# The first tiles of an eight-core decoder layer: order of the angle tables, the row and weight loads, and two tiles' projections

### Which function is being tuned?

```python
h = rms_norm(x, norm_gain[l])
proj = h @ w_in[l]
...
k = partial_rope(rms_norm(b_k.reshape(bsz, s, B_KV_HEADS, B_HEAD_DIM), k_norm_gain), positions)
v = b_v.reshape(bsz, s, B_KV_HEADS, B_HEAD_DIM)
...
ik = partial_rope(layer_norm(i_k, idx_k_ln_gain, idx_k_ln_bias)[:, :, None, :], positions)[:, :, 0]
```

### Which lines change?

The two loads `rows` and `cols` are issued ahead of the first tile of x, `pow2` behind the fourth, on a semaphore of its own. VectorE makes the angles before it scales the first tile, and ScalarE's Sin moves with them. The third tile of x is asked for when the k weights have landed, the fourth when the ik weights have. GpSimd issues the weight loads ahead of the constants. TensorE transposes tiles 0 and 1, makes the keys of both, and then, when v has landed, the values of tile 0, the transposes of tile 2 and the values of tile 1. ScalarE takes the squares of tiles 2, 3 and 4 in other places of its order. No arithmetic is changed.

```diff
--- before.py
+++ after.py
@@ -116,6 +116,7 @@
         self.POOL = self.counter("pool_done")
         self.STAGE = self.counter("stage_done")
         self.CONST = self.counter("const_in", 16)
+        self.POW = self.counter("pow_in", 16)
         self.GAIN = self.counter("gain_in", 16)
         self.X = [self.counter(f"x{i}_in", 16) for i in range(4)]
         self.POS = self.counter("pos_in", 16)
@@ -393,8 +394,7 @@
 
     def sp_const(self, e):
         e.dma_start(out=self.rows, in_=self.rows_d).then_inc(self.CONST.mark("rows"), 16)
-        e.dma_start(out=self.cols, in_=self.cols_d).then_inc(self.CONST.mark("cols"), 16)
-        e.dma_start(out=self.pow2, in_=self.pow2_d).then_inc(self.CONST.mark("all"), 16)
+        e.dma_start(out=self.cols, in_=self.cols_d).then_inc(self.CONST.mark("all"), 16)
 
     def dve_const(self, e):
         e.memset(self.ones, 1.0).then_inc(self.DVE.mark("const", 0), 1)
@@ -422,17 +422,18 @@
         return None if self.own(t) or t < 4 or t >= 32 else self.PE.at("k", "v", t - 4)
 
     def sp_kv(self, e):
+        self.sp_const(e)
         for t in range(32):
             if t == 2:
 
+                e.wait_ge(*self.WKV[0].at("k"))
+            if t == 3:
                 e.wait_ge(*self.WKV[1].at("ik"))
-            if t == 3:
-                e.wait_ge(*self.WKV[2].at("v"))
             if t >= 4:
                 e.wait_ge(*self.DVE.at("k", "xs", t - 4))
             e.dma_start(out=self.x[t % 4], in_=self.xall[t * 128:(t + 1) * 128, :]).then_inc(self.X[t % 4].mark("k", t), 16)
-            if t == 0:
-                self.sp_const(e)
+            if t == 3:
+                e.dma_start(out=self.pow2, in_=self.pow2_d).then_inc(self.POW.mark("all"), 16)
 
         for t in (32, 33):
             e.wait_ge(*self.DVE.at("k", "xs", t - 4))
@@ -465,22 +466,32 @@
     def pe_kv(self, e):
         e.wait_ge(*self.DVE.at("const", "all"))
         self.pe_tr(e, 0)
-        for t in range(32):
+        self.pe_tr(e, 1)
+        e.wait_ge(*self.WKV[0].at("k"))
+        e.wait_ge(*self.WKV[1].at("ik"))
+        self.pe_k(e, 0)
+        self.pe_k(e, 1)
+        e.wait_ge(*self.WKV[2].at("v"))
+        self.pe_v(e, 0)
+        self.pe_tr(e, 2)
+        self.pe_v(e, 1)
+        for t in range(2, 32):
             if t + 1 < 32:
                 self.pe_tr(e, t + 1)
             if t % 4 == 3 and t >= 7:
                 self.pe_ktr(e, (t - 7) // 4)
-            if t == 0:
-                e.wait_ge(*self.WKV[0].at("k"))
-                e.wait_ge(*self.WKV[1].at("ik"))
-            e.wait_ge(*self.ACT.at("k", "hT", t))
-            e.wait_ge(*self.DVE.at("k", "hT", t))
-            h = self.h_of(t)
-            n = 336 if self.own(t) else 320
-            self.pe_proj(e, ("k", "k", t), (self.DVE, "k", "ikn", t), lambda k: h[:, k, :], lambda k: self.wkv[:, k, 0:n], n=n)
-            if t == 0:
-                e.wait_ge(*self.WKV[2].at("v"))
-            self.pe_proj(e, ("k", "v", t), (self.ACT, "k", "V", t), lambda k: h[:, k, :], lambda k: self.wkv[:, k, 336:592], n=256)
+            self.pe_k(e, t)
+            self.pe_v(e, t)
+
+    def pe_k(self, e, t):
+        e.wait_ge(*self.ACT.at("k", "hT", t))
+        e.wait_ge(*self.DVE.at("k", "hT", t))
+        h, n = self.h_of(t), 336 if self.own(t) else 320
+        self.pe_proj(e, ("k", "k", t), (self.DVE, "k", "ikn", t), lambda k: h[:, k, :], lambda k: self.wkv[:, k, 0:n], n=n)
+
+    def pe_v(self, e, t):
+        h = self.h_of(t)
+        self.pe_proj(e, ("k", "v", t), (self.ACT, "k", "V", t), lambda k: h[:, k, :], lambda k: self.wkv[:, k, 336:592], n=256)
 
     def pe_ktr(self, e, g):
         b, before = self.banks.take(("k", "ktr", g), (self.DVE, "k", "kT", g))
@@ -552,26 +563,34 @@
     def act_kv(self, e):
         e.dma_start(out=self.posi, in_=self.pos_d).then_inc(self.POS.mark("all"), 16)
         e.dma_start(out=self.gain, in_=self.gbc_d).then_inc(self.GAIN.mark("k"), 16)
+        self.act_sq(e, 0)
         e.wait_ge(*self.CONST.at("all"))
-        for t in range(2):
-            self.act_sq(e, t)
-            self.act_sd(e, t)
-        self.act_hT(e, 0)
+        self.act_sd(e, 0)
         for which, tab in ((0, self.sin24), (1, self.cos24)):
             e.wait_ge(*self.DVE.at("k", "ang", which))
             e.activation(out=tab, in_=self.trig[3 + which], func=AF.Sin).then_inc(self.ACT.mark("k", "trig", which), 1)
-        self.act_sq(e, 2)
-        self.act_sd(e, 2)
+        self.act_hT(e, 0)
+        self.act_sq(e, 1)
+        self.act_sd(e, 1)
         for t in range(33):
             if t >= 1:
                 self.act_keys(e, t - 1)
             if t + 1 < 32:
                 self.act_hT(e, t + 1)
-            if t + 3 < 32:
+            if t == 0:
+                self.act_sq(e, 2)
+                self.act_sd(e, 2)
+            if t == 1:
+                self.act_sq(e, 3)
+                self.act_sd(e, 3)
+            if 2 <= t < 29:
                 self.act_sq(e, t + 3)
                 self.act_sd(e, t + 3)
             if t >= 1:
                 self.act_ksd(e, t - 1)
+            if t == 1:
+                self.act_sq(e, 4)
+                self.act_sd(e, 4)
             if t % 4 == 3 and t >= 7:
                 self.act_ikT(e, (t - 7) // 4)
 
@@ -647,10 +666,10 @@
         e.tensor_copy(out=self.kT[:, :, g * 512:(g + 1) * 512], in_=pb.rearrange("p (h s) -> p h s", h=2)).then_inc(self.DVE.mark("k", "kT", g), 1)
 
     def dve_kv(self, e):
+        self.dve_trig(e)
         self.dve_xs(e, 0)
+        self.dve_hT(e, 0)
         self.dve_xs(e, 1)
-        self.dve_hT(e, 0)
-        self.dve_trig(e)
         for t in range(33):
             if t + 1 < 32:
                 self.dve_hT(e, t + 1)
@@ -791,6 +810,7 @@
         e.activation(out=self.qst[u % 4], in_=pb[:, 0:512].rearrange("p (c t) -> p c t", c=4), func=AF.Copy).then_inc(self.ACT.mark("q", "T", u), 1)
 
     def dve_q(self, e):
+        e.wait_ge(*self.POW.at("all"))
         e.tensor_scalar(out=self.gqs, in0=self.row(R_GQ), scalar1=float(128 ** -0.5), scalar2=None, op0=ALU.mult).then_inc(self.DVE.mark("gqs"), 1)
         for u in range(2, 34):
             if u == 2:
@@ -1942,8 +1962,8 @@
         self.dve_out(e)
 
     def gpsimd_program(self, e):
+        self.pool_wkv(e)
         self.pool_const(e)
-        self.pool_wkv(e)
         self.pool_kv(e)
         self.pool_q(e)
         self.stage_end(e, 1)
```

### What does the profiler show before the change?

How to read it: one execution, slowest core, us unless ns; L and a number is a source line. 1 busy time by engine, 2 the same in 40 slices (tenths; PEclk the granted TensorE clock), 3 DMA queues, 4 the chain that set the end, 5 groups by cost and what they waited for, 6 DMA issues and landing times.

```text
span 1792.7 us, 30788 instructions; the slowest of 8 cores (1781.4 to 1792.7 us)
## 1 busy us (share of the span) xinstructions
PE 1657.3 (92%) x9922; PEld 834.1 (47%) x10080; DVE 892.2 (50%) x1397; ACT 897.5 (50%) x1533; POOL 391.3 (22%) x526
## 2 busy tenths in 40 slices
PE   3999999888999888988899999999999999999999
PEld 2777654334444334343355454444444444444444
DVE  3888533278997959859679601242511112121111
ACT  3888534577777777787787274674310010101000
POOL 0244564311110122201000101015432222222100
PEclk8999999999999999999999999999999999999999
DMA  9656985688924242113320755536255647484482
GB/s 191 221 192 203 197 129 95 101 101 109 140 38 54 31 54 31 26 32 55 58 31 13 108 96 120 81 48 106 43 99 83 105 71 118 71 147 100 107 193 77
DMA packets 181608, 173.66 MB, mean 97 GB/s; under 512 B 24272, under 2 KB 166864, under 8 KB 176848
## 3 DMA queue, kind: packets, MB, share of 16 engines
q0 software_dynamic: 130416, 94.87, 38.6%
q1 hardware_dynamic: 46144, 67.36, 12.6%
q10 hardware_dynamic: 4896, 9.46, 1.4%
HBM read 248.17 MB, written 18.35 MB: 149 GB/s over the span
## 4 chain that ended last, share of the span: by engine, by line
PE 76%; DVE 8%; issue 6%; DMA 5%; ACT 4%; POOL 1%; DVEq 0%; ACTq 0%; POOLq 0%; SPq 0%
PE ps L375 43%; PE ps L1069 13%; PE ps L1154 4%; DVE junkb L1233 3%; PE ps L1258 3%; PE ps L1272 3%; PE ps L1256 3%; PE ps L1172 2%; DMA wkv<-w_in 2%; DVE xs L608 1%; DMA wbr<-w_m 1%; PE ps L462 1%; ACT relu L1187 1%; DMA wf<-w_in 1%; ACT P L1290 1%
## 5 line engine op out<-in xcount | busy, mean ns | idle before, releaser
L1233 DVE TENSOR_SCALAR_CACHE_REDUCE junkb<-S,bis 128x512 uint8<-128x512 f32 (+7 forms) x160 | 417.0, 2606 | 0.0
L375 PE MATMUL ps<-hT,wl 128*128 128x512 bf16 x1510 | 342.9, 379 | 3.5 <-DVE accm L1864 1.1
L1187 ACT ACTIVATE relu<-ps 128x1024 bf16<-128x1024 f32 x288 | 279.7, 1021 | 97.2 <-PE ps L1154 96.6
L1069 PE MATMUL ps<-hT,wf 128*128 128x512 bf16 x1231 | 302.5, 384 | 20.1 <-ACT relu L1187 5.7
L375 PEld LDWEIGHTS ps<-hT,wl 128*128 128x128 bf16 x1536 | 150.0, 98 | 183.0 <-issue 3.4
L1837 ACT ACTIVATE sg<-ps 128x512 f32<-128x512 f32 x64 | 38.2, 597 | 331.4 <-PE ps L375 322.2
L1069 PEld LDWEIGHTS ps<-hT,wf 128*128 128x128 bf16 x1280 | 112.0, 98 | 175.4 <-issue 80.4
L1864 DVE TENSOR_TENSOR sg<-ps,sg 128x512 f32<-128x512 f32 x64 | 44.3, 692 | 282.6 <-PE ps L375 260.9
L1290 ACT ACTIVATE P<-ps 128x512 bf16<-128x512 f32 x288 | 160.7, 605 | 9.7 <-PE ps L1272 0.2
L1154 PE MATMUL ps<-ikT,iqb 64*128 64x512 bf16 x576 | 97.2, 409 | 24.9 <-issue 12.0
L1272 PEld LDWEIGHTS ps<-Vt,P 128*128 128x128 bf16 x1152 | 86.5, 98 | 64.1 <-issue 5.5
(11 more groups left out here) (208 smaller groups left out, 2043.8 us busy)
## 6 DMA issues: line engine op xcount, KB each, us to landing
x<-xall SPq DMA_DIRECT2D x32, 1024.0 KB, 5.9
wl<-w_in POOLq DMA_DIRECT2D x14, 2048.0 KB, 20.4
wf<-w_in POOLq DMA_DIRECT2D x24, 1024.0 KB, 10.5
wq<-w_in POOLq DMA_DIRECT2D x4, 2048.0 KB, 25.7
wf<-w_mkv POOLq DMA_DIRECT2D x8, 1024.0 KB, 11.1
wl<-w_out POOLq DMA_DIRECT2D x4, 2048.0 KB, 17.9
xo<-xown SPq DMA_DIRECT2D x32, 256.0 KB, 7.4
y<-ot ACTq DMA_DIRECT2D x32, 256.0 KB, 4.2
```

The costliest lines, as they stand in the source:

```text
L375: i = e.matmul(self.bank(b)[:, 0:n], lhsT=lhs(k), rhs=rhs(k), start=(k == 0), stop=(k == kc - 1))
L1069: i = e.matmul(b, lhsT=w[:, k, wc:wc + 128], rhs=self.hT[:, k, hs], start=(k == 0), stop=(k == 15))
L1187: e.activation(out=self.relu_of(i, n), in_=self.psum[:, b0:b0 + 2, :], func=AF.Relu).then_inc(self.ACT.mark("relu", i, n), 1)
L1233: e.tensor_scalar(out=self.junkb[:, 0:nk], in0=Sv, scalar1=mid, scalar2=0.5 - TOPK, op0=ALU.is_ge, op1=ALU.add, accum_out=cnt).then_inc(DV ...
```

### How long did it take before?

| what | value |
|---|---|
| timed runs of the kernel before | 1797.43, 1800.6, 1988.65 us; median 1800.6 us |
| span of the profiled execution, slowest core (core 0) | 1792.7 us |
| spans of all cores in it | 1781.4 to 1792.7 us |
| TensorE busy | 1657.3 us, 92% of the span |
| VectorE, ScalarE, GpSimd busy | 892.2, 897.5, 391.3 us |
| mean traffic of the DMA queues | 97 GB/s, 173.66 MB |

### What was expected?

The prediction took the start to be bound by memory waits and the rest, from about 60 us, by a busy TensorE. A net gain of about 1 us at the start gave 1798.5 us, within 1792 and 1805 us.

### Faster or slower?

Run time went up by 0.78%.

The changed kernel is slower: 1812.62 us median (1810.45 to 1816.27, 4 runs) against 1800.56 us (1797.43 to 1988.65), ratio 1.0078 with a 95% interval of 1.0058 to 1.0097. One run of the kernel before, of 1988.65 us, was disturbed and is not in the ratio. The profiled execution took 1816.27 us, its slowest core spans 1814.7 us. It is the longest of the four runs of the changed kernel, and the profiled one before, 1797.43 us, the shortest of its kernel, so the spans of the two profiles lie further apart than the times.

What follows compares the result with a forecast made beforehand.

Steps and rivals of the forecast that it cites:

- the start waits for memory and that a loss there stays to the end: Before about 60 us the kernel waits for loads; afterwards TensorE is busy 115.8 of 120 us, so early differences stay.
- v would land at about 39 us: At the start, the v weights, sharing DMA engines with x tiles but issued 1 us sooner, land at about 39 us.
- The price per tile that was assumed: In the start's loads, one 1 MB tile of x costs 4.7 us at that stretch's 224 GB/s.
- The strongest way to a slower kernel: At the start, three tiles of x hold v back to 43 us; the start ends 4 us later, about 1804 us.
- the fifth tile's transposes come some 17 us behind v: On TensorE at the start, they begin at about 55 to 56 us, where they began at 56.3 us.
- the second tile's keys fill TensorE's idle time: At the start, these keys move ahead of v, into time in which TensorE sat idle for 5.1 us.
- the angles were hidden and moving them wins nothing: The angles leave the middle of the first tiles, but were hidden behind the weights; no gain was counted.
- the keys might keep TensorE at its higher clock: At the start, the gain becomes 2 us instead of about 1 us if the keys hold TensorE's higher clock.

### Why was the prediction wrong?

The forecast was 1798.5 us within 1792 to 1805 us, a gain of about 1 us; measured were 1812.62 us, ratio 1.0078 (1.0058 to 1.0097). The main cause is that asking for the fourth tile of x before the v weights have landed lets four more 1 MB tiles onto the DMA engines beside v, which then lands 14 us later: the first values begin at 50.9 us where they began at 36.4 us. With the old waits put back into the changed kernel, v came at 38.1 us and the time was that of the kernel before, ratio 1.0010 (0.9999 to 1.0020); with nothing but the early requests put into the kernel before it was 1.0045 (1.0026 to 1.0063). The rest of the loss is the new order of TensorE and ScalarE, which cannot use the tiles that then lie ready.

- **That the start waits for memory and that a loss there stays to the end** was right. The fifth tile's transposes moved by 14.5 us (55.6 to 70.1 us, median of the cores) and the time by 12 to 14 us.
- **That v would land at about 39 us** is the step that failed. The prediction saw that the fourth, fifth and sixth tile would share the DMA engines with v and charged v with the better part of one of them. The trace shows five tiles beside v (5.27 MB, where it was one tile, 1.05 MB), the seventh among them, since the third tile gives its buffer back while v is still under way. v ended last: on the slowest core no packet of x moves after 49.9 us, and the last ones of v do until 50.5 us. Each tile let in cost 3.0 to 3.3 us: v stood at 38.1 us with one tile beside it, at 41.1 us with two (the fifth tile made to wait for v) and at 50.9 us with five. The price per tile that was assumed, 4.7 us from the mean rate of the stretch, was too high. The count was too low: less than one tile was charged, where four came in beyond the one that had been there before. The 1.7 us between 36.4 and 38.1 us stay unexplained. The queues' rows show what v waits for: from 28 to 50.8 us the engines were full (68.2% x, 29.5% weights), and x's share is 3.1 us of all 16 engines for each tile, the price that the runs show. The weights moved 0.73 MB in 1435 packets, 0.5 KB each; a tile of x is 1.05 MB in 144 packets, 7.3 KB each. The Trainium skill, page "DMA: Bandwidth & Descriptors", section on queues, rings and completion order, says that a DMA engine takes turns between its queues a packet at a time. The trace agrees in that both queues move at once from 28 us to the end of x, though the weights had been asked for some 24 us ahead of the fourth tile. In the kernel with the early requests alone the profile counts 1560 packets of weights beside 720 of x from 27.5 to 50.8 us, so it does not show turns of one to one in packets as it counts them.
- **The strongest way to a slower kernel**, three tiles holding v back to 43 us and 1804 us in the end, named the right mechanism with too small a size: v was at 50.9 us.
- **That the fifth tile's transposes come some 17 us behind v** was short by 2 us; they came 19.2 us behind it. The two causes that were named are there: the squares of the fourth tile behind the first values, and the third tile's values waiting for the bank of the second tile's keys (1.1 to 2.7 us). What was missed is what this means when v is late. Four tiles of x lay ready at 50.8 us, and the old order uses them (14.5 us behind v with the early requests alone), the new one does not. With the old order of TensorE and ScalarE put back into the changed kernel the ratio fell from 1.0078 to 1.0044 (1.0028 to 1.0060). So of the loss about 8 us are the early requests and about 6 us the order that could not use what they brought. The split is rough, since the two intervals touch; the traces show it more clearly, 19.2 us behind v against 14.6 us. Without the early requests the new order cost 2.0 us there.
- **That the second tile's keys fill TensorE's idle time** was right and worth nothing. They ran ahead of v, and TensorE then stood still for 4.6 us and 2.3 us behind it. With the old requests and the new order the wait for v was 1.2 us on a core, where it had been 5.1 us, and the fifth tile's transposes were not sooner but 3.6 us later (59.2 against 55.6 us, median).
- **That the angles were hidden and moving them wins nothing** fits what the runs can resolve, some 3 us: with the angles, the constants and the weights' issue moved and the rest of the order old, the ratio (1.0044) was that of the early requests alone (1.0045).
- **That the keys might keep TensorE at its higher clock, for 1 us more** did not come about in the changed kernel: TensorE stood still from about 37 us on, its granted clock is at half (1.2 GHz) from 44 to 50.8 us, and the first values took 3.40 us where the second tile's took 1.91 us. With the old requests it did come about: the clock is at full (2.4 GHz) from 37.7 to 39.6 us on core 0, where the kernel before stood at half, and the first values took 1.91 us instead of 3.57 us. The time was no better for it, as the waits behind them remained.

### What carries over to other kernels?

A wait that holds back a large load until a smaller, needed one has landed is a reservation of the DMA engines. Before moving it forward, count every request that stands behind it in the same queue and whose buffer is free or will become free meanwhile; each of them goes ahead too. If a load must be asked for sooner, put a wait on the next one: with that the ratio fell from 1.0078 to 1.0025. And work taken forward into idle time wins only if the chain behind it does not wait for something else, so look at which buffer or bank and which neighbour on the other engines the moved work now stands behind.

### What did the runs show of the hardware?

In these runs a weight load of 0.5 KB packets landed later by about the time that each load of x beside it takes on all 16 DMA engines: 3.0 to 3.3 us for each 1.05 MB tile, 320 to 350 GB/s, and 3.1 us by the engines' busy time, though the weights were asked for at 4.0 us and the fourth tile at 27.7 us. To be asked for first gave the weights no place ahead. The weights differ from x in packet size, in the queue that carries them and in the conversion to bfloat16; no run tells which of these matters, if any.
